# Moved squares, loads, sums, exponentials and turns, and a fourth place for X, in a hybrid decoder layer on eight cores

## The edit

Each item names its queue.

- **SP:** in groups 1 to 3 the loads of two `hst` tiles (`load_h(i0 + 4)`, `load_h(i0 + 5)`) stand behind the store of h tile `i0 + 3`, the four loads of `u4` and, in groups 1 and 2, the first store of x2, and no longer ahead of them.
- **ACT, POOL, DVE, x tiles 8, 9, 12, 13:** their squares stand earlier among the conv outputs, their `rstd` between the copies `zb`, and their `x_norm` at the end of a group next to `cat_out`, no longer at the head of the next one ahead of `variance`.
- **ACT and DVE, X:** exp of head 3 goes into the place of q of head 0 (`X_of`), so it waits for DVE's reading of head 0 and no longer of head 1; `k_out`, whose output shares that memory, waits for the last reading.
- **Samples in group 3:** DVE's three small sums `samples_sums` stand ahead of `qk_head(3, 0)`, and ACT's exponentials of the samples (`XS`, `LS`) ahead of the decays of heads 2 and 3.
- **Tile 16:** `x_norm(16)`, its turn and `x_turned(16)` stand behind the `cat_out` and `cat_turn` of group 2 (the turn behind two q chunks, `x_turned` at the head of group 3).
- **Samples' key turn:** `k_turn_S` and what reads it stand between units 4 and 5, before behind the x2 turns 12 and 13 ahead of unit 7.
- **Last sum:** `sum_S(3)` stands behind `gate_half(15, 1)`, and `mean_S(3)` behind the last additions of tile 15.

```diff
@@ -310,6 +310,10 @@
+    def X_of(h):
+
+        return q[:, 0, :] if h == 3 else X[:, h % 2, :]
+
     def per_head(ap):
@@ -397,12 +401,12 @@
             load_u4(g, 2)
-            load_h(i0 + 4)
-            load_h(i0 + 5)
             store_h(i0 + 3)
...
                 store_x2(g - 1, 0)
+            load_h(i0 + 4)
+            load_h(i0 + 5)
             load_h(i0 + 6)
@@ -609,17 +613,20 @@
                 zb(g, 0)
+                rstd(0, 8, W("ss0", 8))
                 zb(g, 1)
+                rstd(0, 9, W("ss0", 9))
+            if g == 1:
+                rstd(0, 12, W("ss0", 12))
             zb(g, 2)
+            if g == 1:
+                rstd(0, 13, W("ss0", 13))
             zb(g, 3)
...
                 u_tail(g)
-            if g < 2:
-                rstd(0, 4 * g + 8, W("ss0", 4 * g + 8))
-                rstd(0, 4 * g + 9, W("ss0", 4 * g + 9))
             if g == 2:
@@ -966,8 +973,6 @@
         def samples(k_):
-            if k_ == 7:
-                k_turn_S()
             if k_ in (8, 9, 10, 11):
@@ -1093,13 +1098,13 @@
             transposes(i0 + 3, "x2T", "x2st")
-            if g == 2:
-                transposes(16, "xT", "xnT")
             conv(g, 3)
...
             in_chunk(g + 1, "q", 1)
+            if g == 2:
+                transposes(16, "xT", "xnT")
             norm_sums(g)
@@ -1122,6 +1127,7 @@
         unit(4)
+        k_turn_S()
         unit(5)
@@ -1229,8 +1235,8 @@
         gate_half(15, 0)
+        gate_half(15, 1)
         sum_S(3)
-        gate_half(15, 1)
         spread_S(3)
@@ -1344,10 +1350,10 @@
             if h >= 2:
-                e.wait_ge(*W("qd", g, h - 2))
+                e.wait_ge(*W("qd", g, 0))
             elif g:
                 e.wait_ge(*W("ct_ps", 4 * g - 1))
-            a(X[:, h % 2, :], L[:, h, :], AF.Exp).then_inc(*N("E1", g, h))
+            a(X_of(h), L[:, h, :], AF.Exp).then_inc(*N("E1", g, h))
             lv = L[:, h, :].rearrange("p (c t) -> p c t", t=128)
@@ -1368,6 +1374,7 @@
             e.wait_ge(*W("kt_ps", g, pr))
+            e.wait_ge(*W("qd", g, 3))
             a(ks[:, 2 * pr:2 * pr + 2, 0, :], P.at(("kt", g, pr))[:].rearrange("p (h t) -> p h t", t=512), AF.Copy).then_inc(*N("kt", g, pr))
@@ -1419,14 +1426,14 @@
                 x_square(4 * g + 6)
-            decays(g, 2)
-            decays(g, 3)
             if g == 3:
...
                     a(LS[:, h, :], LS[:, h, :], AF.Exp, -1.0, lbv[:, 8 + h:9 + h]).then_inc(*N("E2S", h))
+            decays(g, 2)
+            decays(g, 3)
             e.preload_act_table_set(SILU_SET)
@@ -1450,19 +1457,19 @@
         z_square(0, 0)
+        x_square(8)
         f_gate(1, (2,))
...
         z_square(0, 1)
+        x_square(9)
         f_gate(1, (3,))
         q_act(1, (0, 1))
-        x_square(8)
         conv_out(0, 2)
...
         q_act(1, (3,))
-        x_square(9)
         mean_square(0)
@@ -1506,16 +1513,16 @@
             f_gate(g + 1, (1,))
+            if g < 2:
+                x_square(4 * g + 8)
             conv_out(g, 2)
...
             f_gate(g + 1, (2, 3))
+            if g < 2:
+                x_square(4 * g + 9)
             conv_out(g, 3)
             z_square(g, 3)
-            if g < 2:
-                x_square(4 * g + 8)
             q_act(g + 1, (0,))
-            if g < 2:
-                x_square(4 * g + 9)
             q_act(g + 1, (1,))
@@ -1550,10 +1557,6 @@
         def samples(k_):
-            if k_ == 7:
-                e.wait_ge(*W("ktS_ps"))
-                e.wait_ge(*W("nkS"))
-                a(ktokS[:TS, :], P.at(("ktS",))[:TS, 0:512], AF.Copy).then_inc(*N("ktS"))
             if k_ in (7, 11, 15, 19):
@@ -1606,6 +1609,9 @@
         unit(5)
+        e.wait_ge(*W("ktS_ps"))
+        e.wait_ge(*W("nkS"))
+        a(ktokS[:TS, :], P.at(("ktS",))[:TS, 0:512], AF.Copy).then_inc(*N("ktS"))
         v_masked(0)
@@ -1760,7 +1766,7 @@
                 e.wait_ge(*W("nk", g, h - 1))
-            e.tensor_tensor(out=qk[:, h, 0, :], in0=q[:, h, :], in1=X[:, h % 2, :], op=ALU.mult).then_inc(*N("qd", g, h))
+            e.tensor_tensor(out=qk[:, h, 0, :], in0=q[:, h, :], in1=X_of(h), op=ALU.mult).then_inc(*N("qd", g, h))
             e.wait_ge(*W("E2", g, h))
@@ -1870,19 +1876,18 @@
-            if g in (1, 2):
-                x_norm(4 * g + 4)
-                x_norm(4 * g + 5)
+            if g == 3:
+                x_turned(16)
             if g:
...
             log_sums(g, 1)
+            if g == 3:
+                samples_sums()
             qk_head(g, 0)
...
             log_sums(g, 3)
-            if g == 3:
-                samples_sums()
             qk_head(g, 1)
@@ -1927,6 +1932,8 @@
                 head_out(0, 3)
+                x_norm(8)
+                x_norm(9)
                 for c in range(4):
@@ -1966,13 +1973,14 @@
             x2_turned(i0 + 2)
-            if g == 2:
-                x_norm(16)
             x2_turned(i0 + 3)
-            if g == 2:
-                x_turned(16)
             for c in range(4):
                 cat_out(g, c)
+            if g == 1:
+                x_norm(12)
+                x_norm(13)
+            else:
+                x_norm(16)
@@ -2097,13 +2105,13 @@
         unit(4)
+        samples(7)
         unit(5)
...
         x2_turned(13)
-        samples(7)
         unit(7)
@@ -2187,7 +2195,6 @@
         out_y(14)
-        mean_S(3)
         gain_S(3)
@@ -2198,6 +2205,7 @@
                 e.tensor_tensor(out=hd[3][:, sl], in0=hd[3][:, sl], in1=yb[:, 0, sl], op=ALU.add).then_inc(*N("h3", 15))
+        mean_S(3)
         e.wait_ge(*W("h3", 16))
```

## The program it belongs to

```python
xn = _rmsnorm(h, norm_mix)
proj = xn @ w_in                      # columns: q, fg, iv, og, ca, cg, 512 each
forget = lb + (1.0 - lb) * sigmoid(fg)
o, s_new = _hgrn2_scan(silu(q), 1.0 - forget, iv, log(forget), s0)   # 4 heads, 128x128 states
o_a = _rmsnorm(o, hgrn_out_norm) * silu(og)
u = ca * sigmoid(cg)
z = depthwise_conv(concat(buf0, u), 31 taps) + bias
o_b = silu(layernorm(z))
h = h + concat(o_a, o_b) @ w_out
xn2 = _rmsnorm(h, norm_ffn)
h = h + (silu(xn2 @ w_gate) * (xn2 @ w_up)) @ w_down                 # 2816 wide
gate = sigmoid(_rmsnorm(h, norm_ple) @ w_ple_gate)
h = h + gate * (p @ w_ple_proj)
y = _rmsnorm(h, norm_final)
```

## Baseline

| | us |
|---|---|
| three runs, median (lowest, highest) | 938.41 (938.17, 939.91) |
| the profiled execution | 938.96 |
| its slowest core's span, core 7 | 937.3 |
| spans of cores 0 to 6 | 932.5, 931.0, 936.0, 934.7, 932.5, 932.3, 935.3 |
| mean granted TensorE clock, cores 0 to 7 | 0.992, 0.994, 0.990, 0.989, 0.991, 0.991, 0.990, 0.990 |
| core 7: PE, DVE, ACT, POOL busy | 889.8, 435.7, 384.0, 164.1 |

### Profiler output for the unedited kernel

How to read it: one execution, slowest core, us unless ns; L and a number is a source line. 1 busy time by engine, 2 the same in 40 slices (tenths; PEclk the granted TensorE clock), 3 DMA queues, 4 the chain that set the end, 5 groups by cost and what they waited for, 6 DMA issues and landing times.

```text
span 937.3 us, 17021 instructions; the slowest of 8 cores (931.0 to 937.3 us)
## 1 busy us (share of the span) xinstructions
PE 889.8 (95%) x5791; PEld 461.2 (49%) x5791; DVE 435.7 (46%) x670; ACT 384.0 (41%) x679; POOL 164.1 (18%) x289
## 2 busy tenths in 40 slices
PE   3999989999898999999999999999999999999996
PEld 1444445445444544444674654646454444444463
DVE  3365587386645655589312221122113444444445
ACT  2574766594566446554321111211122233333323
POOL 5412203101300221323020000100011122121111
PEclk9999999999999999999999999999999999999998
DMA  9955638405746583952179960230630231331311
GB/s 185 157 150 129 109 75 243 145 9 140 208 54 134 164 235 111 172 161 80 57 104 172 152 91 1 36 55 1 90 101 25 73 96 57 87 97 48 96 60 57
DMA packets 70124, 98.81 MB, mean 105 GB/s; under 512 B 4363, under 2 KB 53131, under 8 KB 70025
## 3 DMA queue, kind: packets, MB, share of 16 engines
q1 hardware_dynamic: 40409, 68.33, 25.3%
q0 software_dynamic: 29632, 29.40, 22.3%
HBM read 100.83 MB, written 27.13 MB: 137 GB/s over the span
## 4 chain that ended last, share of the span: by engine, by line
PE 79%; DVE 7%; issue 5%; ACT 4%; DMA 3%; POOL 1%; SPq 0%; DVEq 0%; ACTq 0%; POOLq 0%
PE pg L872 32%; PE pg L1155 16%; PE pg L728 9%; PE pg L1181 6%; PE pg L845 4%; PE pg L726 2%; PE pg L760 2%; DMA x2s<-x2st 2%; PE pg L1189 1%; DMA hst<-xp 1%; PE pt L710 1%; ACT L L1241 1%; PE pt L1172 1%; PE pg L1164 1%; ACT junk L1240 1%
## 5 line engine op out<-in xcount | busy, mean ns | idle before, releaser
L872 PE MATMUL pg<-xn2T,slot 128*128 128x512 bf16 (+1 forms) x1600 | 289.1, 342 | 0.0
L872 PEld LDWEIGHTS pg<-xn2T,slot 128*128 128x128 bf16 x1600 | 155.3, 98 | 129.3 <-issue 4.1
L1983 DVE TENSOR_TENSOR hid<-hid,pg 128x512 bf16<-128x512 bf16 (+1 forms) x110 | 65.3, 594 | 208.7 <-PE pg L872 201.2
L1155 PE MATMUL pg<-wdn,hid 128*128 128x512 bf16 x704 | 156.7, 379 | 0.0
L1240 ACT ACTIVATE hid<-pg 128x512 bf16<-128x512 f32 (+1 forms) x110 | 57.2, 521 | 219.3 <-PE pg L872 219.2
L1155 PEld LDWEIGHTS pg<-wdn,hid 128*128 128x128 bf16 x704 | 68.3, 98 | 79.3
L516 POOL TENSOR_SCALAR ss<-ss 128x1 f32<-128x1 f32 (+1 forms) x65 | 23.3, 358 | 378.4 <-ACT junk L1240 192.2
L728 PE MATMUL pg<-xnT_odd,win 128*128 128x512 bf16 x256 | 61.1, 394 | 8.2 <-ACT og L1240 6.6
L728 PE MATMUL pg<-xnT_even,win 128*128 128x512 bf16 x256 | 60.7, 394 | 2.6 <-DVE xnT_even L1676 1.5
L1181 PE MATMUL pg<-wpgs,xn3T 128*128 128x512 bf16 x256 | 62.1, 387 | 0.0
L2120 DVE TENSOR_TENSOR hd<-hd,pg 128x512 f32<-128x512 f32 x32 | 22.0, 688 | 82.3 <-PE pg L1155 77.4
(11 more groups left out here) (252 smaller groups left out, 1105.8 us busy)
## 6 DMA issues: line engine op xcount, KB each, us to landing
u<-uds SPq DMA_DIRECT2D x64, 135.0 KB, 3.8
hst<-xp SPq DMA_DIRECT2D x16, 512.0 KB, 5.7
h1s<-hst SPq DMA_DIRECT2D x16, 512.0 KB, 4.6
hd<-h1s SPq DMA_DIRECT2D x16, 512.0 KB, 4.5
yp<-yb SPq DMA_DIRECT2D x15, 512.0 KB, 3.0
xst<-xp SPq DMA_DIRECT2D x11, 512.0 KB, 7.2
win<-w_in POOLq DMA_DIRECT2D x5, 1024.0 KB, 23.5
slot<-wg POOLq DMA_DIRECT2D x5, 1024.0 KB, 12.9
```

The costliest lines, as they stand in the source:

```text
L872: ins = e.matmul(bk[:, :cn], lhsT=w[:, k, 128 * n:128 * n + 128], rhs=xn2T[min(col, 3)][:, k, c0 - 512 * min(col, 3):c0 - 512 * min(col, 3 ...
L1155: ins = e.matmul(bk[:], lhsT=hid[:, k, tok(i)], rhs=wd[:, k, 512 * half:512 * half + 512], start=(k == 0), stop=(k == 21))
L1983: e.tensor_tensor(out=h_, in0=h_, in1=B.at(("ff", k_, 1))[:, :cn], op=ALU.mult).then_inc(*N("hid", k_))
```

## Expected

PE, busy 889.8 of 937.3 us, was taken as the bound. Gains 3.1 + 2.8 + 0 + 2.2 + 4.0 + 0 + 1.4 = 13.5 from 938.96 gave 925.4; forecast 922 to 928 (chance 0.60), range 921 to 931.

## Timing with the edit

Faster: a run takes 1.3% less time than it did.

| | before | after |
|---|---|---|
| median of four runs (lowest, highest), us | 938.8 (938.17, 939.91) | 926.16 (925.66, 927.47) |
| ratio, 95% interval | | 0.9866 (0.9849 to 0.9883) |
| span of the slowest core, us | 937.3 | 924.0 |
| spans of the eight cores, us | 931.0 to 937.3 | 920.2 to 924.0 |

The kernel is 12.6 us faster, where 13.5 were forecast from the profiled execution. In some executions the cores of one die show a lower mean granted clock and the time is 2 to 17% longer; these are left out of all times and ratios here.

A forecast was written before the change was run, and what follows sets the result against it.

The forecast's parts named there:

- A: Group 1: DVE and ACT chains move earlier, shrinking PE's 2.73 wait for og and the slow clock behind it; 3.1 us gained.
- B: End of group 1: x2 store lands 3 earlier, PE's 1.7 of waits and 1.15 of slow clock go; 2.8 us gained.
- E: Group 3: ACT's idle 2.48 goes, PE's og wait falls from 3.87 to 1.4, plus 1.5 of clock; 4.0 us gained.
- D: End of group 2: earlier x2 store and later tile 16 turn both remove PE's 2.17 wait; 2.2 us gained.
- G: The end: last gate half no longer behind the 1.12 wait and 1.06 sum; 2.0 less 0.6 back, 1.4 us gained.
- the flight of 5 or less: Expected sign in the changed kernel's profile: x2 stores in flight 5 or less, against 8.31 before.
- C: Group 2, PE's waits for z and key copies: small gains given back at tile 16's square; 0, upper bound 0.8.
- F: Samples' key turn: new PE wait of 1.3 for nkS behind unit 4, the old 1.36 goes; 0 gained.
- Rival 1: Loads behind the x2 store slow it as much as loads ahead; 9.7 gained, 929.3 us, chance 0.15.
- Rival 2: PE's clock falls all the same behind the short gaps that remain; 4.9 less gained, 930.3 us, chance 0.12.
- Rivals 3 and 5: 3: ACT, DVE chains as long as PE's, 934, chance 0.05; 5: other waits end at the same time, 938.4, chance 0.03.
- Rival 4: Slower than before: ACT's square of x tile 8 waits for a late load ahead of group 1; 940.4 us, chance 0.03.

The follow-up runs named there:

- the last kernel: Changed kernel with key turn one unit later, last mean between the halves, and ACT's square of tile 16 behind the ks copies: 923.26 us, ratio 0.9844.
- the three kernels: Those with the last sum ahead of the last gate half: before (938.8 us), before with loads alone moved (935.71), changed with that sum put back (926.71).

## Looking back

### Why the prediction held, and which of its steps did not

The time, 926.16, lies 0.8 from the forecast and within the range. That is partly luck of the core: the terms were sized on core 7 and compared with the slowest core. On core 7 misses of both signs cancel (A 0.5 too large, B 0.5 and E 0.4 too small). On the median core A, B, D and G are too large, and A to G add up to 10.7.

**A, 3.1 forecast, 2.6 on core 7 and on the median core (2.3 to 2.7).** The mechanism is shown by the squares undone alone (+2.8). The step that failed is "ACT behind it is 3.1 earlier". Against the norm sums of group 0 ACT's `og` did come 3.1 earlier, but PE's next need is z, which came 2.5 earlier: ACT's last layer norm output waited 0.55 for DVE's scaling (the rows of ACT above), which the working did not look at. The wait of 0.32 for a turned x tile's copy ahead of `k_turn` was not foreseen either. The sum took X's 1.11 idle as part of the gain; X undone gave A back nothing.

**B, 2.8 forecast, 3.3 on core 7, 1.0 on the median core.** The order of the loads is the cause of most of it (loads alone: 0.7 on the median core). The step "if it lands 3 earlier" was 2.3 in fact (8.31 to 6.0), and the flight of 5 or less came on two of eight cores only. The sum also left two things out. The wait for `cat` grew from 0.34 to 0.65, since the x2 waits had hidden a part of it. And the slow clock had cost more than the 1.15 of those 16 matmuls: the mean granted clock of B on core 7 was 0.96 and is 1.00, which over 41.3 is about 1.7. The size was that of core 7; six cores had gone through B in 38.2 to 39.1 where it took 41.3.

**C, 0 forecast, 0 measured.** The number held and one step did not. ACT's exp of head 3 and `og` come about 0.5 earlier, but this is given back at the last layer norm output, which waits 0.56 for DVE's scaling of z, and not at the square of tile 16, as the working said: that square waits 1.46 now and waited 1.37 before. So the wait for the key copies grew by 0.1 to 0.50, not to 1.2. That the square holds the stretch all the same is shown by the last kernel.

**D, 2.2 forecast, 2.1 on core 7, 1.6 on the median core.** "Both remove the 2.17" holds in a stronger form: on most cores either does, and only both undone bring it back (with tile 16 early again two cores stand at 40.1 and 40.7, with the loads ahead again one at 41.6). The fallback, "if the store still lands late some 1 is left", fell: with the loads ahead again D stayed at 38.75 to 39.02 on seven of eight cores.

**E, 4.0 forecast, 4.4 measured.** Nearest to its working: the idle 2.48 went whole, PE's wait shrank by 2.87, not 2.48, and the clock's 1.5 came with it. What the working did not say is how the two parts share it. It credited the sums and X for one gain, and X undone costs 0.4, the samples' work undone 1.0; with both undone (and the loads and tile 16) all of it is back.

**F, 0 forecast, 0.26 measured.** The new wait was put at 1.3 and is 1.26, and the old one went. Shown by the turn put back.

**G, 1.4 forecast, 1.4 on core 7 from the first half of the gate on, 1.0 on the median core.** The size is right on core 7 and the cause is wrong. The step that failed is that DVE's 1.91 of waiting came from the wait and the sum ahead of the last half. It came from the clock in that half (3.52 us where 1.90 is full speed). With the clock at full the old place is 0.2 faster; whether the move is what kept the clock up stays open.

**The rivals.** Rival 1 (loads behind the store slow it as much) fell: 6.0 with the loads behind it, 7.9 with two of them ahead, with the same bytes in the queue; on the median core 5.7 and 7.3. By the rule of the Trainium skill (DMA: Bandwidth & Descriptors, "Queues, rings and completion order") each DMA engine takes the descriptors of one queue in ring order, so that was to be expected, and these numbers agree with it. Rival 2 (the clock falls all the same) fell: the granted clock is 1.00 in A to F on all eight cores, where it had a mean of 0.96 in A and 0.98 in E on each of them before. Rivals 3 and 5 fell with A and E. Rival 4 (ACT waits for x tile 8) did not happen; the timeline of ACT on core 7 shows the square starting with no wait, right behind z's block, and it does so on the other seven cores:

```profile
83.69 0.63 ACT L1246 ACTIVATE lnsq<-z 128x512 bf16<-128x512 f32 x1
84.23 1.04 ACT L1246 ACTIVATE junk<-xst 128x1024 bf16<-128x1024 f32 x1
```

### What to carry to other kernels

Size a gap on every core, not on the slowest alone: where a stretch's length differs from core to core in one execution, part of it can be the clock, and what that costs one core in one run another core may not pay. Before one part of a change is thrown out because undoing it costs little, undo it together with the part that touches the same wait: here 0.4 and 1.0 alone stood against 4.4 when both were undone. And an instruction that waits for a load belongs behind what another engine is waiting for on the same queue, as ACT's square of tile 16 showed with 1.1 us for one moved line.

### What the runs showed of the hardware

**The same wait does or does not cost the clock.** A wait of 1.96 us was followed by 24 matmuls in 5.34 on one core and in 7.03 on another of the same execution. Nor does a longer wait always cost it: with the loads alone moved, core 1 waits 3.87, as core 7 did before, and its 24 matmuls take 5.34, not 6.86:

```profile
289.04 5.34 PE L728 MATMUL pg<-xnT_odd,win 128*128 128x512 bf16 x24 [3.87 <-ACT og L1240]
```

Two cores of that execution, 1 and 3, have a granted clock of 1.00 in all of E and take 84.6; the other six take 86.1 to 87.4 at a mean of 0.96 to 0.98. Early in the program the chunk behind a wait of 1.58 us, which the change does not touch, took 3.61 on core 7 before and 5.05 after:

```profile
75.80 5.05 PE L735 MATMUL pg<-xnT_odd,win 128*128 128x512 bf16 x16 [1.58 <-DVE xnT_odd L1682]
```

The windows of that core give the granted clock between 76 and 78 as 0.50:

```profile
76.00:78.00 2.00, 2.00 (x6) 0.72 (x5) 0.81 (x3) 1.19 (x2) 1.41 (x3) 0.50 0.94 144
```

Over the fourteen kernels this chunk, behind waits of 1.6 to 2.1, took more than 3.65 on 35 of 112 cores, none of them in the profile of the kernel before and four in that of the kernel with the loads alone. The longest is 6.56, 2.9 us more than at full clock. In the profile of the changed kernel the three cores that have it, 5, 6 and 7, are the three slowest. What decides it on a given core stays open: it was not tried.

**The place of the last sum.** Why the last half lost the clock on 11 of 24 cores behind a wait of 1.1 us and the 16 one-column matmuls of the sum, and never without them, and why on 6, 4 and 1 of 8 in the three kernels, was not taken apart further; a kernel with the wait but without those matmuls would tell.
